# Spatial-gate bias moved from TensorE to VectorE, rope tables first in a layer's transfers, new interleavings of the two layers

### What is the reference?

```python
def sgu_mixer(u, v, ln_g, ln_b, w_s, b_s):          # branch a
    v = layernorm(v, ln_g, ln_b)
    vb = v.reshape(B, nb, 128, 8, 64)                # 2 blocks of 128 tokens, 8 groups of 64
    ws = jnp.where(tri[None], w_s, 0.0)
    mixed = einsum('gts,bnsgc->bntgc', ws, vb) + b_s.T[None, None, :, :, None]
    return u * mixed.reshape(B, S, 512)

for l in range(2):
    xn = rmsnorm(x, pre_g[l]);  proj = xn @ w_in[l]
    y_a = sgu_mixer(...) * silu(z_a)
    y_b = mla_mixer(...) * silu(z_b)                 # rope on q and k_r
    y_c = chunk_band_mixer(...) * silu(z_c)          # relative bias table
    br = einsum('bsnc,ncd->bsnd', ys, w_branch[l])
    merged = sum(sigmoid(g_logits + gate_b[l]) * br)
    x = x + rmsnorm(merged @ w_out[l], post_g[l])
```

### Which lines change?

The selector matmuls of the gate and the selector table are gone; the bias table is stored spread to 128 partitions x 512, so it can be added by VectorE to half a bank at a time, in front of the product. The table with the cosines, sines and the rotation matrix (g3) is issued first among a layer's transfers instead of fourth. The strings of layer0 and layer1 are new for TensorE, ScalarE, VectorE and GpSimd (SyncE's stay); of the strings only TensorE's are shown.

```diff
-C3 = Layout([("cmask", 256), ("e8", 512)])
-M3 = Layout([("ws", 1024), ("bs", 128)])
+C3 = Layout([("cmask", 256)])
+M3 = Layout([("ws", 1024), ("bs", 512)])
...
     "layer0": {
         "pe": (
-            "dddddtdtdddddeoddddddddddddddddoeeeodeodoeoeeooddedeeeedoddoedeoeddddeeoddddddoodooeddedooosodsddd"
+            "dddddtdtdddddeoododddddddddeeeddeoddoddeooeeoddedeedodooeoeedeeeedddddddddddddoodooeoodedddodossddd"
...
     "layer1": {
         "pe": (
-            "ddddddtdtddddeoooeddddddddddeeddeododddeoeeooddedeeodooooddddeeedeoeedooooeededododddddddddddssddd"
+            "dddddtdtdddddeoooeddddddddddeeddeododdeoeeooddedeeeedodooeoodeeedoddooooeededoddddoddddddddddssddd"
...
             def sgu(l, b):
                 ps = bank(SD2, ("sgu", l, b))
-                pe.wait_ge(("va.t", l, b), ("ws.t", l), ("d.k3",))
-                for m in range(4):
-                    o = ps[:, m * 128:(m + 1) * 128]
-                    mm(o, c3v("e8")[0:8, m * 128:(m + 1) * 128], m3v("bs")[0:8, :], m == 0, False)
+                pe.wait_ge(("va.t", l, b), ("ws.t", l))
                 for m in range(4):
                     for i in range(2):
                         g = 2 * m + i
                         t = mm(ps[64 * i:64 * i + 64, m * 128:(m + 1) * 128], va[:, b, g * 64:g * 64 + 64],
-                               m3v("ws")[:, g * 128:(g + 1) * 128], False, True)
+                               m3v("ws")[:, g * 128:(g + 1) * 128], m == 0, True)
...
+                e.dma_start(g3_at, g3[l, :, :]).then_inc(*sc.lands("d_g3", ("d.g3", l)))
                 if l == 0:
                     e.dma_start(k3[:, :], c3).then_inc(*sc.lands("d_k3", ("d.k3",)))
                 e.dma_start(mt3[:, :], m3[l, :, :]).then_inc(*sc.lands("d_m3", ("d.m3", l)))
                 e.dma_start(lnr, lng[l, :, :].partition_broadcast(128)).then_inc(*sc.lands("d_ln", ("d.ln", l)))
-                e.dma_start(g3_at, g3[l, :, :]).then_inc(*sc.lands("d_g3", ("d.g3", l)))
                 e.dma_start(brel, rel[l, :, :].rearrange("p (a k) -> p a k", a=8)).then_inc(
...
+                if nm[0] == "s":
+                    d.wait_ge(("d.m3", l))
+                    tt(yf[i], src, pairs(m3v("bs")[:, 128 * rows.start:128 * rows.stop]), ADD).then_inc(
+                        *d.says(("y.b", nm, t), frees=key))
+                    d.wait_ge(("y.b", nm, t))
+                    src, key = yf[i], None
                 stt(yf[i], src, 0.5, zs[:, rows, q0:q0 + 128], MUL, MUL).then_inc(*d.says(("y.f", nm, t), frees=key))
```

More of the change, by code:

```diff
@@ L307 @@
         "pe": (
-            "dddddtdtdddddeoddddddddddddddddoeeeodeodoeoeeooddedeeeedoddoedeoeddddeeoddddddoodooeddedooosodsddd"
+            "dddddtdtdddddeoododddddddddeeeddeoddoddeooeeoddedeedodooeoeedeeeeddddddddddddoodooeoodedddodossddd"
             "dddddddddddddddddddddddddddddddddddddddddpppppppppppppppp00p11p0011ppprppp"
@@ L311 @@
         "act": (
-            "eaoswwwwwwtwtwwtwwweedwdddoodwdwdddwwdwdwdwedweeodwdooeedwwedoeewodeeodwwdwdeoobweeoeeowwwwwwowsos"
-            "ssoewoesssowowoddsddwsdwwdwdwdwdwdwdwdwdwdwdwdwdwdwdwdwdwdwdwdwwwmwmwwmwmwwmwmwwmwmbwwww000w00w1w0"
-            "11011110000011111wrrwwr"
+            "aeoswwwwwwtwtwwtwwweedwdddodowdwedddowwdwdeeowdowdeedwweoodweedeeowdwboodeoeeodwweedwdwwwwwwwoooew"
+            "essssosssowwowwoddddwsdwdwsdwdwdwdwdwdwdwdwdwdwdwdwdwdwdwdwdwdwwwmwmwwmwmwwmwmwwmwmbwwww000w00w1w0"
+            "11011110001111100wrrwwr"
         ),
         "dve": (
-            "ddwwdwdwdwdwdwttddwwdwdwdeeowdeeowdodddddwwwdwydwydwydwydewoydoyeoewdeeyodwydeoweeydweyodewywdoywu"
-            "ewooeeuoeeuwwuwwwwossowsoosssweososwwoddddssdwwdwdwdwdwdwdwdwdwdwdwdwdwdwdwdwdwdwdwdwddwddwddwmddw"
-            "mddwddwddmwmddwddwddmwddmwddwmwmwwww0000w0011w11011001110000w011111www"
+            "ddwwdwdwdwdwdwttddwwdwdwdeeowdeeowdodddddwwowdwydwyeodwydeoyewdeeyodwwyoeedeywedoyewodwooydeoyeedw"
+            "weedyyuwwuwuwuwwwowoosseowssssosswowwoddddsdwwdsdwwdwdwdwdwdwdwdwdwdwdwdwdwdwdwdwdwdwddwddwddwmddw"
+            "mddwddwmddwmddwddwmddwmddwddwmwmwwww0000w0011w11011001110000w111110www"
         ),
         "pool": (
-            "eoeoyyyyyyyywwwwwwwwwwwwwwwwwwwwwwwwwwwwwwwwwwwwwwwwwwwwwwwwwwwwwwwwwwwwwwwwwwwwwwwwwwwwwwwwwwwsss"
-            "saaaateedodoeeeoooeeoeeeeeoyyyyoooooeeeeeossoooossesossmmmmmmmm"
+            "oeoeyyyyyyyywwwwwwwwwwwwwwwwwwwwwwwwwwwwwwwwwwwwwwwwwwwwwwwwwwwwwwwwwwwwwwwwwwwwwwwwwwwwwwwwwwwsss"
+            "saaaateedoodeooeoeeeoeeeeeooooooyeeeeeyyyoooooesssssossmmmmmmmm"
         ),
@@ L334 @@
         "act": (
-            "aeowswwwwwwtwtwwtwweedwdddoowdddweddwowdwdweoeodwdeewdoeodwweedoeewdboowoowddwdwedweeoeewooeoeowwo"
-            "owwwwsssswssswwwddddssdwwdwdwdwdwdwdwdwdwdwdwdwdwdwdwdwdwdwdwdwwwmwmwwmwmwwmwmwwmwmbwww0000011111"
+            "aoewswwwwtwwtwwtwwweeddddoodwdewdddowwwdwdeeooweewddeooweewdeoedwdwoodbeoeeowdeeowwwoodeoeodwowdww"
+            "wowwwswssssswswwdsddddwwsdwdwdwdwdwdwdwdwdwdwdwdwdwdwdwdwdwdwdwwwmmwwwmwmwwmwmwwmmbwwww0000011111"
         ),
         "dve": (
-            "dwdwdwdwddwdwdwwttddwdwwdeeowdeeowdodddddwwowdwydwyeodwydeeyoeedwoydwoyedeeoyweedwoywoodwdoyydwywd"
-            "wyuewoeeueewoooueowuowowwwsswsssswswswddddwssdwdwdwdwdwdwdwdwdwdwdwdwdwdwdwdwdwdwdwdwddwddwddwddmw"
-            "ddmwddwddmwddmwddwddmwddmwddwmwmwww00000001111111"
+            "dwdwdwdwdwddwwttddwdwwdwdeeoweedododddddwwowdwywdyeoweeoeeddoyydwweodeeyweyoedwoydwooyedoeyeoweeww"
+            "wowdoyodeuouoydwyuwwuwowwwsswsssswswwsdsddddwsdwwdwdwdwdwdwdwdwdwdwdwdwdwdwdwdwdwdwddwddwddwddmdmd"
+            "wdwddwdmdwddmwddwdwddwdmdmwdmwmwwww00000001111111"
         ),
         "pool": (
-            "yeoeoyyyyyyywwwwwwwwwwwwwwwwwwwwwwwwwwwwwwwwwwwwwwwwwwwwwwwwwwwwwwwwwwwwwwwwwwwwwwwwwwwwssssaaaate"
-            "edoodeoeeooeeooeeeeeoooooyyyyeeeeeoooooeosssssssmmmmmmmm"
+            "oeyeyyyyyyoywwwwwwwwwwwwwwwwwwwwwwwwwwwwwwwwwwwwwwwwwwwwwwwwwwwwwwwwwwwwwwwwwwwwwwwwwwwwsaaaassste"
+            "edoodoeooeeeeoeoeeeeoooooeeeeeyoooooyeyyosssssssmmmmmmmm"
         ),
@@ L2566, in consts @@
     put(G3, g3, "rm", rm)
[L2567 to L2570, removed]
     return c0, c1, c3, np.stack([g3, g3])
@@ L2641, in lay_out @@
         put(M3, m3[l], "ws", f["sgu_w_2"][l].transpose(2, 0, 1))
-        put(M3, m3[l], "bs", f["sgu_b_2"][l])
+        put(M3, m3[l], "bs", f["sgu_b_2"][l].reshape(4, 2, 1, 128).repeat(64, 2).transpose(1, 2, 0, 3).reshape(128, 512))
         lng[l, 0], lng[l, 1] = f["sgu_ln_g_2"][l], f["sgu_ln_b_2"][l]
```

### What does the profiler show before the change?

How to read it: one execution, slowest core, us unless ns; L and a number is a source line. 1 busy time by engine, 2 the same in 40 slices (tenths; PEclk the granted TensorE clock), 3 DMA queues, 4 the chain that set the end, 5 groups by cost and what they waited for, 6 DMA issues and landing times.

```text
span 950.7 us, 19619 instructions
## 1 busy us (share of the span) xinstructions
PE 926.1 (97%) x7932; PEld 862.2 (91%) x7932; DVE 692.4 (73%) x1063; ACT 520.4 (55%) x941; POOL 226.5 (24%) x194
## 2 busy tenths in 40 slices
PE   9999999989999999999999999999899999999997
PEld 8999887889999988788999899998699998999995
DVE  6988874478999895576778775576759887655684
ACT  8653464446666665464655475444746565554443
POOL 3445221341212221004214130032033232310140
PEclk9999998799999999999999999999999999999999
DMA  8543200135555555556544435555384444445551
GB/s 316 178 156 112 90 5 2 50 129 178 178 184 189 183 176 180 175 172 240 190 129 163 155 109 197 184 186 192 100 310 156 150 150 143 162 161 190 179 178 44
DMA packets 41561, 150.19 MB, mean 158 GB/s; under 512 B 4608, under 2 KB 4864, under 8 KB 41216
## 3 DMA queue, kind: packets, MB, share of 16 engines
q1 hardware_dynamic: 39456, 141.54, 44.7%
q10 hardware_dynamic: 2016, 7.41, 2.2%
HBM read 147.88 MB, written 1.05 MB: 157 GB/s over the span
## 4 chain that ended last, share of the span: by engine, by line
PE 90%; DVE 4%; ACT 2%; DMA 2%; issue 1%; POOL 0%; ACTq 0%; DVEq 0%; SPq 0%
PE ps L727 88%; PE ps L1054 2%; DMA gts<-in_g 1%; ACT whi L1268 1%; DVE wlo L1684 1%; ACT xh L1268 1%; DVE ht L1692 0%; DMA raw<-in_ws 0%; DVE S L1684 0%; ACT tmp L1268 0%; PE ps L1157 0%; ACT L1268 0%; DVE xl L1692 0%; DVE pcraw L1684 0%; POOL fS L2264 0%
## 5 line engine op out<-in xcount | busy, mean ns | idle before, releaser
L1268 ACT ACTIVATE whi<-raw 128x1024 fp32r<-128x1024 f32 (+1 forms) x264 | 278.0, 1055 | 297.7 <-PE ps L727 290.2
L727 PE MATMUL ps<-xh,whi 128*128 128x256 f32 (+2 forms) x1440 | 414.4, 288 | 2.6 <-ACT xh L1268 1.1
L727 PE MATMUL ps<-xl,whi 128*128 128x256 f32 (+2 forms) x1440 | 409.0, 284 | 1.5 <-DVE xl L1692 1.5
L1684 DVE TENSOR_TENSOR wlo<-raw,whi 128x1024 fp32r<-128x1024 f32 (+1 forms) x256 | 324.7, 1272 | 117.3 <-ACT whi L1268 116.4
L727 PE MATMUL ps<-xh,wlo 128*128 128x256 f32 (+2 forms) x1440 | 408.4, 284 | 0.0
L727 PEld LDWEIGHTS ps<-xh,whi 128*128 128x128 f32 x1440 | 273.0, 190 | 9.4 <-issue 7.3
L727 PEld LDWEIGHTS ps<-xl,whi 128*128 128x128 f32 x1440 | 272.4, 189 | 2.8 <-DVE xl L1692 2.2
L727 PEld LDWEIGHTS ps<-xh,wlo 128*128 128x128 f32 x1440 | 273.3, 190 | 0.0
L2264 POOL TENSOR_TENSOR gts<-gts 128x256 f32<-128x256 f32 x32 | 30.3, 956 | 150.5 <-DVE gts L1692 149.8
L727 PE MATMUL ps<-yh,whi 128*128 128x256 f32 x232 | 65.3, 281 | 0.0
L727 PE MATMUL ps<-yl,whi 128*128 128x256 f32 x232 | 65.2, 281 | 0.0
(11 more groups left out here) (345 smaller groups left out, 1331.4 us busy)
## 6 DMA issues: line engine op xcount, KB each, us to landing
raw<-in_ws SPq DMA_DIRECT2D x262, 512.0 KB, 3.3
h<-in_rel ACTq DMA_DIRECT2D x2, 1024.0 KB, 15.1
qc<-in_gam ACTq DMA_DIRECT2D x3, 512.0 KB, 4.7
mt<-in_m ACTq DMA_DIRECT2D x2, 576.0 KB, 7.6
h<-in_hT SPq DMA_DIRECT2D x4, 272.0 KB, 5.2
gts<-in_lng ACTq DMA_DIRECT2D x2, 512.0 KB, 9.4
out<-ht SPq DMA_DIRECT2D x4, 256.0 KB, 2.0
gts<-in_g ACTq DMA_DIRECT2D x2, 448.0 KB, 11.8
```

The costliest lines, as they stand in the source:

```text
L727: return e.matmul(o, l, r, start=start, stop=stop, skip_group_check=True)
L1268: return e.activation(o, a, f, bias=bias, scale=scale, accum_out=acc)
L1684: return e.tensor_tensor(o, a, b, op)
```

### How fast was the old version?

| | before |
|---|---|
| median of 3 runs | 951.72 us (950.87 to 951.91) |
| the profiled execution's own time | 952.47 us |
| its span in the trace | 950.7 us |
| mean granted TensorE clock | 0.988 of full |
| TensorE busy (matmuls) | 926.1 us, 97% |
| VectorE busy | 692.4 us, 73% |
| ScalarE busy | 520.4 us, 55% |
| GpSimd busy | 226.5 us, 24% |
| TensorE's share of the chain that ended last | 90% |

### What was expected?

TensorE, busy for 97% of the span, was taken to bound the kernel where the change acts. The sum was 951.7 - 4.3 (bias matmuls) - 2.2 (rope tables) = 945.2 us, in a range of 942.8 to 948.6.

### Did it help?

The edit hardly moved the run time (-0.36%).

| | before | after |
|---|---|---|
| median of 20 runs each | 951.43 us | 948.38 us (943.1 to 951.5) |
| ratio after / before | | 0.9964, 95% interval 0.9950 to 0.9978 |
| profiled execution: time / span | 952.47 / 950.7 us | 949.93 / 948.2 us |
| its mean granted TensorE clock | 0.988 | 0.986 |
| TensorE / VectorE busy | 926.1 / 692.4 us | 923.0 / 697.2 us |

The change makes the kernel faster by 0.36%, 3.05 us, with an interval of 2.1 to 4.8 us; 6.5 us were forecast.

A forecast was written before the change was run, and what follows sets the result against it.

The forecast's parts named there:

- the removal of the bias matmuls: In the gates of both layers, TensorE is freed of four stretches of 1.08 us, 4.3 us in all.
- The additions on VectorE: In the gate, eight VectorE additions of about 0.41 us, 3.3 us in all, needed only later, so charged at nothing.
- the second term, the rope tables: Layer 0's rope step: with the tables issued first, TensorE's 2.18 us wait goes, counted as 2.2 us.
- The new orders: Step orders in the two layers: they may win or lose some waits, with little left to gain; counted as zero.
- The slower case: TensorE's steps stand ahead of later VectorE results; waits of about 9 us outweigh the 6.5, for 954 us; chance 0.03.

### Why was the prediction right in direction and too large?

Times are compared below in two ways: as medians, and at like clock, which means between straight lines of time against the mean granted TensorE clock of each execution (0.71 us per 0.001 of clock, one slope for all kernels).

**What makes the kernel faster is the removal of the bias matmuls.** The prediction put them at 1.08 us per gate and 4.3 us for the four gates, since TensorE bounds the layers. With only the bias moved to VectorE the kernel before became 4.4 us faster at like clock (+-0.6; ratio of the medians 0.9946, interval 0.9921 to 0.9970), and its trace shows layer 1 shorter by 2.23 us, which is two gates. This step was right, in mechanism and size.

**The additions on VectorE cost nothing that can be measured**, as the prediction charged. They take 3.3 us of VectorE, 0.42 us each, and the gain with the bias part alone is the whole of the removed matmul time.

**The step that failed is the size of the second term, the rope tables: TensorE stood 2.18 us for the product that uses them, and with the tables issued first "the 2.2 us go".** The mechanism is right: with the tables first none of four traces shows TensorE waiting for that product (krz). The size was that of one execution. With the tables fourth, four traces (the kernel before twice, the same with its boundaries filled by small matmuls, and with the bias part alone) had TensorE waiting 2.2, 0.4, 0.3 and 0.0 us, as the tables landed 13.8, 12.1, 12.0 and 11.6 us after their issue; the prediction was worked out from the longest. With the tables moved alone, the kernel before gained 0.6 us at like clock (+-0.7), and in layer 0 0.51 us against the second trace of the kernel before, where it is 2.25 against the first. With 0.6 in place of 2.2, the sum is 4.9 us instead of 6.5; the changed kernel measured 4.8 us under before at like clock (+-0.5).

**The new orders were counted as zero**, and that held: with the orders of before put back, the changed kernel took 947.58 us against 948.38, and the two layers, taken between the same VectorE reciprocals in both traces, differed by 0.1 and 0.2 us. The slower case, in which VectorE's additions and the orders make new waits of 9 us, did not come: the largest new wait of TensorE on another engine in the two layers is 0.2 us.

**Not in the prediction at all was the granted clock.** The traces of the kernels before and after, read together, say that the two layers lost 6.6 us and that the boundaries ahead of each of them got 3.1 us longer in all, because TensorE ran at 1.2 GHz there after and at 2.4 GHz before, behind the same waits of 0.4 to 0.8 us. That the layers lost just what was forecast is no confirmation, since the trace before is the one from which the 2.2 us were read. The slow boundaries explain that pair of traces, and the first of them lies ahead of everything that the change touches. Four more traces with the same gaps unfilled show full clock at both, but only with the old orders; with the new orders the second boundary was at full clock in the one trace with filled gaps. With the gaps filled by small matmuls in both kernels the difference stayed 3.9 us in the medians. The Trainium skill, page "TensorE: Matmul & The Clock Gate", section "Part 1: The HAM clock gate", says that the number of slow matmuls with which one and the same kernel starts changes from run to run. The traces here show the like at a later place: eight slow matmuls at the first boundary in one of six traces with the same steps and waits up to there, and none in the other five.

From 4.8 us at like clock to the measured 3.05, the mean clock accounts for some 0.6 us (0.9861 after against 0.9869 in 52 executions of before, at 0.71 us per 0.001). The rest is a matter of which executions stand for the kernel before, and of means or medians: in the means the changed kernel lies 4.3 us under those 52 and 3.5 us under the 20 of the first comparison, whose clock is not on record, and 3.05 is the same comparison in medians. The interval of that comparison, 2.1 to 4.8 us, holds all three. Whether the small difference in mean clock is more than chance stays open. The measured 948.38 us lies only 0.2 us below the upper end of the predicted range, so that it still falls inside is in part luck.

### What carries over to other kernels?

Where one engine is busy all the time, as TensorE is here, work taken off it is worth its distance from start to start, and this could be read from one trace (1.08 us per gate read, 1.1 measured). A wait for a transfer cannot: its length in one trace is one draw, so look at a second trace, or at how much later the table lands than it is wanted, before it enters a sum at full size. And before a difference of two traces is explained by the change, compare the stretches that the change does not touch, and the granted clock in them.

### What did the runs show of the hardware?

A transfer of 448 KB, issued fourth behind three other table transfers on the same queue, landed after 11.6 to 13.8 us in four traces; issued first it took 6.8 to 7.6 us in four. In the trace of the changed kernel TensorE's clock fell to half at two boundaries whose single waits were 0.4 to 0.8 us, and that cost about 1.5 us each time; with identical steps and waits it did not fall at the first of them in five other traces. Most of the missing clock lies elsewhere: in all eight traces the granted clock between 140 and 220 us, in the first block, was 0.85 to 0.89. The time of one kernel spreads with the mean clock: the changed one from 943.1 us at 0.994 to 951.5 us at 0.984, more than everything that the change was worth.
